# Two attentions in one software pipeline, packed stick-breaking sums, wide projections and a first unit in halves

**Profiler page.** The page is one execution under the profiler, slowest core; times in us unless marked ns, Lnnn a source line. Parts: engine busy times, 40 slices in busy tenths (PEclk is TensorE's granted clock), DMA queues, the critical chain, the costliest instruction groups (busy, mean ns, idle before and its releaser), DMA issues.

```text
span 1040.7 us, 16579 instructions
## 1 busy us (share of the span) xinstructions
PE 1031.5 (99%) x5978; PEld 886.6 (85%) x5978; DVE 715.1 (69%) x1139; ACT 576.6 (55%) x859; POOL 1.0 (0%) x8
## 2 busy tenths in 40 slices
PE   9999999999999999999999999999999999999997
PEld 7999888788888888898878888888998878888886
DVE  6897569687766656578676766665678668555664
ACT  5655675674645444464565545444568657444541
POOL 0000000000000000000000000000000000000000
PEclk9999999999999999999999999999999999999999
DMA  8845445455565556546424755555354336665541
GB/s 287 297 166 181 142 142 177 155 182 194 177 206 184 200 189 235 170 157 221 140 85 142 245 198 184 193 185 193 127 192 162 122 122 204 205 206 193 183 141 41
DMA packets 53656, 185.34 MB, mean 178 GB/s; under 512 B 5968, under 2 KB 9184, under 8 KB 53600
## 3 DMA queue, kind: packets, MB, share of 16 engines
q1 hardware_dynamic: 52544, 183.51, 51.7%
q10 hardware_dynamic: 1056, 1.06, 0.3%
HBM read 183.48 MB, written 1.07 MB: 177 GB/s over the span
## 4 chain that ended last, share of the span: by engine, by line
PE 97%; DVE 1%; DMA 0%; ACT 0%; issue 0%; SPq 0%; DVEq 0%; ACTq 0%
PE ps L425 21%; PE ps L427 20%; PE ps L426 20%; PE ps L828 15%; PE ps L831 8%; PE ps L517 3%; PE ps L596 2%; PE ps L803 2%; PE ps L620 1%; PE ps L806 1%; PE ps L502 1%; PE ps L500 1%; PE ps L501 1%; DMA raw<-stream 0%; PE ps L1052 0%; PE ps L1010 0%
## 5 line engine op out<-in xcount | busy, mean ns | idle before, releaser
L1569 DVE TENSOR_TENSOR wlo<-raw,whi 128x1024 fp32r<-128x1024 f32 x339 | 411.6, 1222 | 162.2 <-ACT whi L1124 158.8
L1124 ACT ACTIVATE whi<-raw 128x1024 fp32r<-128x1024 f32 x339 | 354.1, 1057 | 187.1 <-PE ps L427 124.4
L425 PE MATMUL ps<-whi,y_hi 128*128 128x512 f32 (+1 forms) x524 | 206.2, 393 | 0.0
L426 PE MATMUL ps<-wlo,y_hi 128*128 128x512 f32 (+1 forms) x524 | 203.6, 388 | 0.0
L427 PE MATMUL ps<-whi,y_lo 128*128 128x512 f32 (+1 forms) x524 | 203.5, 388 | 0.0
L828 PE MATMUL ps<-hT,whi 128*128 128x512 f32 x696 | 173.8, 392 | 0.0
L828 PEld LDWEIGHTS ps<-hT,whi 128*128 128x128 f32 x696 | 126.3, 189 | 23.4
L427 PEld LDWEIGHTS ps<-whi,y_lo 128*128 128x128 f32 x524 | 98.4, 188 | 20.6
L425 PEld LDWEIGHTS ps<-whi,y_hi 128*128 128x128 f32 x524 | 98.5, 188 | 19.3 <-issue 0.5
L426 PEld LDWEIGHTS ps<-wlo,y_hi 128*128 128x128 f32 x524 | 98.6, 188 | 18.5
L831 PEld LDWEIGHTS ps<-hT,wlo 128*128 128x128 f32 x696 | 94.9, 190 | 6.8
(11 more groups left out here) (255 smaller groups left out, 1055.6 us busy)
## 6 DMA issues: line engine op xcount, KB each, us to landing
raw<-stream SPq DMA_DIRECT2D x339, 512.0 KB, 4.0
x<-x_in SPq DMA_DIRECT2D x2, 512.0 KB, 3.8
arena<-scratch ACTq DMA_DIRECT2D x1, 1024.0 KB, 11.5
arena<-rb SPq DMA_DIRECT2D x1, 1024.0 KB, 6.8
bm<-decay SPq DMA_DIRECT2D x1, 1024.0 KB, 6.8
out<-arena SPq DMA_DIRECT2D x4, 256.0 KB, 2.1
cst<-const SPq DMA_DIRECT2D x1, 906.0 KB, 9.2
arena<-gfin SPq DMA_DIRECT2D x1, 512.0 KB, 5.8
```

The lines of the kernel that those rows point to most:

```text
L425: pe.matmul(o, a[0], b[0], start=start, stop=False)
L426: pe.matmul(o, a[0], b[1], start=False, stop=False)
L1124: act.activation(whi[:, u % RING, :], raw[:, u % RAW, :], ACT.Copy).then_inc(sem("hi_done"), 1)
L1569: dve.tensor_tensor(wlo[:, u % RING, :], raw[:, u % RAW, :], whi[:, u % RING, :].bitcast(F32), ALU.subtract).then_inc(sem("lo_done"), 1)
```

**Timings so far.**

| what | value |
|---|---|
| time, median of 3 runs | 1042.75 us (1042.2 to 1042.91) |
| profiled execution | 1042.52 us, its span 1040.7 us |
| TensorE (PE) busy | 1031.5 us, 99% of the span |
| PE's share of the chain that ended last | 97% |
| VectorE (DVE) busy | 715.1 us, 69% |
| ScalarE (ACT) busy | 576.6 us, 55% |
| granted TensorE clock, mean | 0.998 |
| first matmul of a weight unit starts | 10.64 us |
| all waits of PE that the profile names | 2.8 us, in five places |
| start to start, matmuls of 512 columns | 0.23 us |
| start to start, matmuls of 256 columns | 0.12 us |
| last VectorE operation of the chain starts | 1037.08 us, 0.55 us long |

**Reference program.**

```python
# layer 1: cb, cc, ch are 512-wide column blocks of h @ w_in
y_conv = cb * _short_conv(cc * ch, conv_w[l])
bias = rel_bias[_t5_bucket(t[None, :, None] - idx)]          # top-k attention

def fox_attention(q, k, v, log_f):                           # layer 2, "forget gate"
    ...
        s = jnp.einsum('bqhd,bkhd->bhqk', qb, k).astype(jnp.float32) * scale
        s = s + cq[..., :, None] - cum[..., None, :]
        mask = k_pos[None, :] <= q_pos[:, None]
        p = jax.nn.softmax(jnp.where(mask, s, -jnp.inf), axis=-1)
        return jnp.einsum('bhqk,bkhd->bqhd', p.astype(v.dtype), v)

def chunked_relpos_attention(q, k, v, rel_bias):             # layer 2
    ...
    s = jnp.einsum('bcqhd,bckhd->bhcqk', qc, kb).astype(jnp.float32) * scale
    s = s + bias[None, :, None]
    p = jax.nn.softmax(jnp.where(valid, s, -jnp.inf), axis=-1)
    out = jnp.einsum('bhcqk,bckhd->bcqhd', p.astype(v.dtype), vb)

def stick_breaking_attention(q, k, v):                       # layer 3
    ...
        log_beta = jax.nn.log_sigmoid(z)
        log_keep = jnp.where(mask, jax.nn.log_sigmoid(-z), 0.0)
        suffix = lax.cumsum(log_keep, axis=3, reverse=True) - log_keep
        a = jnp.where(mask, jnp.exp(log_beta + suffix), 0.0)
        return jnp.einsum('bhqk,bkhd->bqhd', a.astype(v.dtype), v)
```

**Patch.**

- `cc`, `ch`, `cb` (convolution) and `fq`, `fk` (forget-gate queries and keys), 20 units, are computed in the form of the MLP up units. Each half of a job (2 units) takes a pair of banks; ScalarE copies the crossed half out, and VectorE adds it (and, for `fq` and `fk`, scales the result in one more operation).
- The forget-gate attention starts three units later, and its last three steps share the places of the first three steps of the chunked attention: 15 places on PE in place of 18.
- The stick-breaking sums of heads 0 and 1 stand in one place with the scores of the next pair, which use other banks: 6 places in place of 8.
- Unit 0 of the stream is loaded, rounded and subtracted in halves. ScalarE normalizes the first token tile, the bias-table matmul (`t5_ps`) stands after the first transposes with its operands loaded early, and the warm-up matmuls are 16 at the start in place of 14, 2 and 5.
- The last tile of the output is scaled in parts of 640 columns (VectorE) and 384 columns (ScalarE, in two passes) in place of 512 and 512, and the stored parts are those.
- The order of the first four units of each output projection changes in the stream, its wait on the forget-gate result is split, the rotation of the latent queries is done in two halves, and unused constants are dropped.

```diff
-WARM = (14, 2, 5)
+WARM = 16
...
 BRANCHES = (0, 2, 1)
+WIDE = ("cc", "ch", "cb", "fq", "fk")
...
-        steps_ab = {(14 + n, 1): [(1, n)] for n in range(-1, 8)}
-        steps_ab.update({(23, 0): [(2, -1)], (23, 1): [(2, 0)], (24, 0): [(2, 1)]})
+        steps_ab = {(17 + n, 1): [(1, n)] for n in range(-1, 5)}
+        steps_ab.update({(23, 0): [(1, 5), (2, -1)], (23, 1): [(1, 6), (2, 0)], (24, 0): [(1, 7), (2, 1)]})
         for n, at in enumerate(((25, 1), (26, 0), (26, 1), (27, 0), (27, 1), (28, 0))):
             steps_ab[at] = [(2, n + 2)]
+        steps_ab_v = {at: [s for s in steps_ab[at] if s not in ((1, 5), (2, -1))] for at in steps_ab}
+        steps_ab_v.update({(22, 1): [(1, 5)], (24, 1): [(2, 2)], (25, 1): ()})
         steps_cd = {(24 + (n + 1) // 2, (n + 1) % 2): [(3, n)] for n in range(-1, 8)}
-        SB_SCORES = {8: 0, 11: 1, 14: 2, 17: 3}
-        SB_SUMS = {u + 2: p for u, p in SB_SCORES.items()}
+        SB_SCORES = {8: 0, 10: 1, 13: 2, 17: 3}
+        SB_SUMS = {10: 0, 13: 1, 16: 2, 19: 3}
+        SB_BANK = (W0, W2, W0, W0)
...
+        def wide_part(name, h):
+
+            n = wide_no[name, h]
+            store = flat_hS if JOBS[name]["u0"] < JOBS["mlp0"]["u0"] else att
+            b = 2 * ((pair_of[name] + h) % 2)
+            return n, ps[:, b:b + 2, 0:S], ps[:, b:b + 2, S:2 * S], c3(store[:, n % 2 * 512:n % 2 * 512 + 512], a=2)
...
+            sp.dma_start(raw[:, 0, 0:512], stream[0, :, 0:512]).then_inc(sem("ld_half"), 16)
             sp.dma_start(sml[:], small).then_inc(sem("id_in"), 16)
...
-            for u in range(RAW):
+            sp.dma_start(raw[:, 0, 512:UNIT], stream[0, :, 512:UNIT]).then_inc(sem("ld0"), 16)
+            sp.dma_start(cst[0:32, C_OH:N_CONST], const[0:32, C_OH:N_CONST]).then_inc(sem("relb_in"), 16)
+            sp.dma_start(stat[0:32, 232:240], relb).then_inc(sem("relb_in"), 16)
+            for u in range(1, RAW):
                 load(u, u)
-            sp.dma_start(cst[:, P:N_CONST], const[:, P:N_CONST]).then_inc(sem("c_in"), 16)
-            sp.dma_start(stat[0:32, 232:240], relb).then_inc(sem("relb_in"), 16)
+            sp.dma_start(cst[:, P:C_OH], const[:, P:C_OH]).then_inc(sem("c_in"), 16)
...
+                if n in WIDE:
+                    pairs += [((n, h), ("wide", wide_no[n, h] + 1)) for h in range(2)]
+                elif n in by_vector:
                     pairs.append((n, ("evac_v", evac_v_no[n])))
...
+                if name in WIDE:
+                    if k % 2 == 0:
+                        j["bank"] = pair_free((name, k // 2))
+                    o = ps[:, j["bank"] + k % 2, :]
+                    pe.wait_ge(sem("hi_done"), u + 1)
+                    for kt in range(KT):
+                        pe.matmul(o, whi[:, u % RING, kt * P:(kt + 1) * P], hTw[:, kt, :], start=kt == 0, stop=False)
+                    pe.wait_ge(sem("lo_done"), u + 1)
+                    for kt in range(KT):
+                        m = pe.matmul(o[:, 0:S], wlo[:, u % RING, kt * P:(kt + 1) * P], hT[0][:, kt, :], start=False,
+                                      stop=kt == KT - 1)
+                    m.then_inc(sem("used"), 1)
+                    if mid is not None:
+                        mid()
+                    return
...
-                    pe.wait_ge(sem("n_x"), t + 1)
+                    pe.wait_ge(sem("n_x" if t else "n_x0"), 1)
                     for k in range(4):
                         m = tr(ps[:, W0 + k, t * P:(t + 1) * P], x_n[:, t, k * P:(k + 1) * P])
                         if t == 1:
                             m.then_inc(sem("n_tr" if k % 2 else "f_tr"), 1)
-                    warm_up(WARM[t + 1])
+                pe.wait_ge(sem("relb_in"), 32)
+
+                pe.matmul(ps[0:8, 2, 0:384], stat[0:32, 232:240], cst[0:32, C_OH:C_OH + 384], start=True,
+                          stop=True).then_inc(sem("t5_ps"), 1)
 
             def second_turn():
 
...
-                pe.wait_ge(sem("lo_done"), u + 1)
-                for t in range(TT):
-                    for kt in (2 * k, 2 * k + 1):
-                        if t == 0:
-
-                            pe.wait_ge(sem("n_lo" if kt % 2 else "f_lo"), k + 1)
-                        c = (kt % 2) * 512
-                        m = three(ps[:, j["bank"] + t, :], h_all(kt, t), wsl(u, c, c + 512), kt == 0, False)
+                order = [(t, kt) for t in range(TT) for kt in (2 * k, 2 * k + 1)]
+                if k == 0:
+                    order = [(t, kt) for kt in range(2) for t in range(TT)]
+                else:
+                    pe.wait_ge(sem("lo_done"), u + 1)
+                for t, kt in order:
+                    if k == 0 and t == 0:
+
+                        pe.wait_ge(sem("lo_done" if kt else "lo_half"), 1)
+                    if t == 0:
+
+                        pe.wait_ge(sem("n_lo" if kt % 2 else "f_lo"), k + 1)
+                    c = (kt % 2) * 512
+                    m = three(ps[:, j["bank"] + t, :], h_all(kt, t), wsl(u, c, c + 512), kt == 0, False)
                 m.then_inc(sem("used"), 1)
 
...
-                    pe.wait_ge(sem("relb_in"), 16)
-
-                    pe.matmul(ps[0:8, W0, 0:384], stat[0:32, 232:240], cst[0:32, C_OH:C_OH + 384],
-                              start=True, stop=True).then_inc(sem("t5_ps"), 1)
+                    pe.wait_ge(sem("t5_row"), 1)
                 if u == 11:
...
-                if p >= 1:
-
-                    pe.wait_ge(sem("sb_a"), p)
-                else:
+                if p >= 2:
+
+                    pe.wait_ge(sem("sb_a"), 2 * p - 3)
+                if p == 0:
 
                     pe.wait_ge(sem("sb_c"), 1)
+                b = SB_BANK[p]
                 for j in range(2):
...
+            def wide_cross(name, h):
+                n, _, crossed_half, to = wide_part(name, h)
+                act.wait_ge(sem("used"), JOBS[name]["u0"] + 2 * h + 2)
+                if n >= 2:
+
+                    act.wait_ge(sem("wide"), n - 1)
+                act.activation(to, crossed_half, ACT.Copy).then_inc(sem("w_cross"), 1)
+
...
+            act.wait_ge(sem("n_rq"), 1)
+            act.activation(y_end[:, 0, 0:512], x[:, 0, 0:512], ACT.Copy, scale=stat[:, 6:7]).then_inc(sem("n_x0"), 1)
...
-            for b in range(4):
+            act.wait_ge(sem("ld_half"), 16)
+            act.activation(whi[:, 0, 0:512], raw[:, 0, 0:512], ACT.Copy).then_inc(sem("hi_half"), 1)
+            first_hi_x(0)
+            act.wait_ge(sem("ld0"), 16)
+            act.activation(whi[:, 0, 512:UNIT], raw[:, 0, 512:UNIT], ACT.Copy).then_inc(sem("hi_done"), 1)
+            first_hi_x(1)
+            hi(1)
+            first_hi_x(2)
+            first_hi_x(3)
+            act.activation(y_end[:, 0, 512:D], x[:, 0, 512:D], ACT.Copy, scale=stat[:, 6:7]).then_inc(sem("n_x0"), 1)
+            for b in (2, 3):
                 hi(b)
-                if b < 2:
-                    first_hi_x(2 * b)
-                    first_hi_x(2 * b + 1)
-                else:
-                    hi_x(0, b)
+                hi_x(0, b)
+            act.wait_ge(sem("t5_ps"), 1)
+            act.activation(t5_row, ps[0:8, 2, 0:384], ACT.Copy).then_inc(sem("t5_row"), 1)
+            act.wait_ge(sem("t5_row"), 1)
+            act.dma_start(scratch[:, 0:384], t5_row).then_inc(sem("t5_out"), 16)
             for u in range(4, LEAD):
                 hi(u)
...
+            act.wait_ge(sem("end_g"), TT)
+            act.wait_ge(sem("end_r"), TT)
+            v = y_end[:, 1, 640:D]
+            act.activation(v, v, ACT.Copy, scale=rs[:, 1:2]).then_inc(sem("end_p"), 1)
+            act.wait_ge(sem("end_q"), TT)
+            act.wait_ge(sem("end_p"), 1)
+            act.activation(v, v, ACT.Copy, scale=stat[:, 7:8]).then_inc(sem("y_last"), 1)
...
+            def wide_sum(name, dst, h, scale=None):
+
+                n, straight, _, crossed_half = wide_part(name, h)
+                dve.wait_ge(sem("w_cross"), n + 1)
+                dve.tensor_tensor(dst[:, 2 * h:2 * h + 2, :], straight, crossed_half, ALU.add).then_inc(sem("wide"), 1)
+                if scale is not None:
+                    dve.wait_ge(sem("wide"), n + 1)
+                    v = dst[:, 2 * h:2 * h + 2, :]
+                    m = dve.scalar_tensor_tensor(v, v, scale, rsB.unsqueeze(1).to_broadcast([P, 2, S]), ALU.mult, ALU.mult)
+                    if h == 1:
+                        m.then_inc(sem("evac_v"), 1)
+
...
-            lo(0)
+            def lo_half(c, ready, signal):
+                dve.wait_ge(sem(ready), 1)
+                dve.tensor_tensor(wlo[:, 0, c], raw[:, 0, c], whi[:, 0, c].bitcast(F32), ALU.subtract).then_inc(sem(signal), 1)
+
+            lo_half(slice(0, 512), "hi_half", "lo_half")
             first_lo_x(0)
+            lo_half(slice(512, UNIT), "hi_done", "lo_done")
             first_lo_x(1)
-            x_norm(0, 1)
...
-                for half in range(2):
```

(52 more changed lines are left out.)

122 lines of the change are left out of this document (67 added, 55 removed).

**Outcome.** The kernel needs nearly the same time, 0.3% less.

The changed kernel took 1039.34 us (median of 9 runs, 1039.03 to 1040.05) against 1042.36 us for the kernel before (median of 9 runs, 1042.17 to 1044.02): a ratio of 0.997, 95% interval 0.9961 to 0.9978. That is 3.0 us faster, 1039.0 us were forecast. The profiled execution of the changed kernel took 1039.85 us, in the upper part of its runs, with a span of 1038.1 us; the spans of the two traces differ by 2.6 us.

What follows compares the result with a forecast made beforehand. TensorE was taken as the bound, busy 99% of the span. Wide projections 1.6, start 0.9, bias-table matmul 0.7, places 0.9 and tail 0.3 us sum to 4.4 us, less 0.7 us of waits: 1039.0 us, range 1036.8 to 1041.5.

Steps and rivals of the forecast that it cites:

- TensorE bounds the kernel: Whole kernel: TensorE busy 99% of the span, so only its own sequence, the wait before the first unit and the tail count.
- The wide form saves 0.08 us a unit: Convolution and forget-gate projections: 2.79 us a unit in place of 2.87 us, twenty units give 1.6 us.
- The start gives 1.6 us: Before the first unit: halves of the first unit give 0.9 us, the bias-table matmul moved there 0.7 us.
- five fewer give 0.9 us: Attention steps between weight matmuls: leaving and returning costs an estimated 0.2 us a place, five fewer give 0.9 us.
- The tail gives 0.3 us: End of the kernel: splitting the last VectorE scaling with ScalarE gives 0.3 us.
- 0.7 us of new waits: Bank pairs emptied every two units and two softmax steps within half a unit: 0.7 us taken off the gain.
- the strongest way to be wrong: Merged attention steps near the forget-gate part's end: VectorE falls behind, PE waits 1.2 us at six steps, about 1045.5 us.

**Why the prediction was right in the sum and wrong in three of its terms.**

The kernel became 3.0 us faster (1042.36 to 1039.34 us), 1039.0 us were forecast from 1042.75 us. The main cause is the wide form of the five projections (16 matmuls a unit in place of 24, eight of them of 512 columns): with those 20 units put back in the narrow form the changed kernel took 1041.01 us, and its trace shows 0.94 us more in layer 1 and 0.65 us more in layer 2.

**TensorE bounds the kernel, and only its own sequence and the two ends count: right.** VectorE got 4.6 us and ScalarE 4.5 us more work in the two traces, and the kernel still became faster; PE's share of its span stayed 99%.

**The wide form saves 0.08 us a unit, 1.6 us in all: right.** 1.59 us were measured. The unit went from 2.87 us to 2.79 us. Both forms stream 6,144 columns; the wide one needs 16 matmuls for them, not 24. Matmuls of 256 columns started every 0.1196 us (5.74 us for 48) and those of 512 every 0.227 us, so one more matmul for the same columns costs 2 x 0.1196 - 0.227 = 0.012 us, and eight fewer save an estimated 0.10 us, against 0.08 us measured. Against 512 columns at 2.4 GHz, 0.213 us (the granted clock was 0.999 of that), each matmul here pays 0.014 us. The Trainium skill, "TensorE: Matmul & The Clock Gate", section "Wait — 56ns, not 53.3ns?", gives a fixed cost of about 2.5 ns per matmul in back-to-back matmuls; in this kernel, where every matmul has its own weight load, the trace shows 13 to 14 ns, and the trace decides.

**The start gives 1.6 us (0.9 us from loading and splitting the first unit in halves, 0.7 us from the bias-table matmul moved ahead of it): wrong, it was 0.23 us in the trace, up to the first matmul of the index scores (the indexer).** This step failed twice. First, the first weight matmul started at 10.16 us, not about 9.7 us: 0.48 us earlier than before. The forecast shortened the chain of rounding and subtracting by a half of each, and took for granted that nothing else stood behind it. The chain of waits of the changed kernel up to there:

```profile
7.38 0.73 ACT arena L1294
8.11 0.14 issue
8.24 1.06 PE ps L561 x8
9.31 0.74 PE ps L596 x2
10.05 0.11 issue
10.16 0.47 PE ps L443
```

The input, its normalization on ScalarE (L1294) and the transposes (L561) now set the start, not the weights, whose first low half VectorE has done at 9.34 us. The bias-table matmul (L596) stands in this chain but adds almost nothing: with it put back in its old place, and the input 0.11 us earlier, PE waited there until 10.06 us for the split of the transposed activations on ScalarE and VectorE. Besides, the input landed later: VectorE's first operation on it began at 4.13 us before, at 4.44 us in the changed kernel, and at 4.33 to 4.53 us in all seven traces with the new order of loads. From that operation to the first weight matmul 6.51 us passed before and 5.72 us after, 0.79 us less; the later landing took 0.31 us of it back. (There is one trace of before; whether the new order delays it was not tested.)

Second, what was won was given back at 29 us. TensorE came 1.4 us earlier to the third projection: its last matmul ahead of it started at 27.82 us after and at 29.25 us before. The PSUM banks that this projection takes still held an earlier result that ScalarE had to copy out, and ahead of that copy ScalarE had a rounding whose weights had not landed. After:

```profile
27.82 0.28 PE L445 MATMUL ps<-whi,hT 128*128 128x260 f32 x1
29.04 0.39 PE L443 MATMUL ps<-hT,whi 128*128 128x256 f32 x1 [0.93 <-ACT arena L1204]
29.26 0.28 PE L444 MATMUL ps<-hT,whi 128*128 128x256 f32 x1
```

Before:

```profile
27.53 1.01 ACT L1145 ACTIVATE arena<-ps 128x1024 f32<-128x1024 f32 x1
...
29.25 0.28 PE L427 MATMUL ps<-whi,hT 128*128 128x260 f32 x1
29.38 0.28 PE L425 MATMUL ps<-hT,whi 128*128 128x256 f32 x1
```

There the copy was done at 28.54 us, and TensorE came after that. That this is the cause was shown from three sides. With the bias-table matmul put back in its old place the kernel stayed nearly as fast (1039.57 us) and the wait vanished. With the copy moved ahead of the rounding, the wait vanished and the kernel took 1038.66 us, 0.7 us less, with all later work 1.2 us earlier in the trace. With both, the stretch up to the indexer was 0.90 us longer than with the copy alone moved, so the old place costs that much once nothing waits. With the copy moved, the indexer started 1.40 us earlier than in the kernel before (42.45 and 43.85 us): the forecast 1.6 us were nearly there to be had, and ScalarE's order kept them back.

**A place (a point between two weight units at which small matmuls of an attention stand) costs 0.2 us, five fewer give 0.9 us: wrong as a rule, half right in size.** The new tables, with the little else that changed there, gave 0.49 us in layer 2 with the projections narrow on both sides (296.60 to 296.11 us), and 0.01 us in layer 3 (the old stick-breaking tables gave 293.18 us there, the new ones 293.17 us). The 0.32 us against 0.23 us from which the price was taken was the way into one place, that of the bias-table matmul with its 32 rows; the places that were put together saved less. A place of stick-breaking sums, 384 columns each, starts 0.17 us after weight matmuls of 384 columns that themselves follow each other every 0.17 us, so the two that were put together saved nothing. Of the attention's three places each saved 0.11 us (0.33 us over the three, read from the starts of the weight matmuls). The other 0.2 us of layer 2's gain is another thing: a step of the chunked attention that started 0.54 us after the last weight matmul, because VectorE had not finished with the scores of an earlier step, now starts after 0.32 us, since that softmax was put ahead in VectorE's order. The two parts of the change also hang together: with the old tables the wide form would have saved 0.23 us in layer 2 in place of 0.65 us, as TensorE then stands idle 0.28 us for the forget-gate sums, which costs it 0.36 us, and keeps that late step.

**The tail gives 0.3 us: wrong, it cost 0.1 us.** The last token tile was scaled in 640 columns on VectorE and 384 on ScalarE in place of twice 512 on VectorE. From the last matmul to the end were 6.36 us before, 6.46 us after, and 6.31 us with the old tail put back. The timeline of ScalarE and VectorE of the changed kernel at the end:

```profile
1033.92 0.61 ACT L1625 ACTIVATE arena<-arena,stat 128x384 f32<-128x384 f32 x1
...
1034.38 0.61 DVE L2386 TENSOR_SCALAR arena<-arena,stat 128x640 f32<-128x640 f32 x1
1034.63 0.62 ACT L1628 ACTIVATE arena<-arena,stat 128x384 f32<-128x384 f32 x1
```

VectorE scales 640 columns in 0.61 us; ScalarE needs 0.61 and 0.62 us for 384 columns, twice, and ends at 1035.25 us, 3.61 us after the last matmul. VectorE alone, with the old tail put back, ended 3.75 us after it (1034.14 + 1.00 us, last matmul 1031.39 us), so the arithmetic did become 0.14 us shorter. But the end hangs on SyncE, which issues the last two stores one behind the other in 0.81 us, and starts with the first part. Its timeline in the changed kernel, and then with the old tail:

```profile
1035.02 0.81 SPq L435 DMA_DIRECT2D out<-arena  x2
```

```profile
1034.71 0.81 SPq L432 DMA_DIRECT2D out<-arena  x2
```

That is 3.38 us after the last matmul in the changed kernel and 3.32 us with the old tail: the first part grew from 512 to 640 columns, and the split of the second part has nothing to shorten. The rest of the 0.15 us is in the stores themselves, which landed 2.2 to 2.3 us after their issue (320 and 192 KB) and 2.0 to 2.2 us with the old tail (256 KB each). The Trainium skill, "ScalarE: Activation LUTs", section "What ACT_TABLE_LOAD costs", gives 0.28 us plus 0.833 ns per element for an operation with one per-partition operand, which would be an estimated 0.60 us for 384 columns; the trace agrees.

**0.7 us of new waits: right in size, wrong in place.** The forecast expected them from bank pairs emptied every two units and from two softmax steps in half a unit. Neither showed a wait in the trace after, so VectorE didn't fall behind at the shared steps, which had been named as the strongest way to be wrong (1.2 us at each of six steps). The wait was 0.9 us at the start, as told above.

**Not priced: the rotation in halves.** The prediction left it out. With the rotation of the latent queries back in one piece, TensorE waited 0.3 us for them again and the stretch with layer 3's mixer was 0.50 us longer. So the sum came out near in good part by luck, as errors offset each other: the start gave 1.4 us less than forecast, places and tail 0.8 us less, the rotation 0.5 us more; and the 0.7 us taken off for waits, which the measured start already holds, make up most of the rest. By the traces the gain was 2.6 us against 3.7 us forecast. The medians differ by 3.0 us, as the profiled execution was among the slower ones of the changed kernel.

**What to carry to other kernels.**

When a change makes the bound engine arrive earlier, look up when each buffer that it next needs was free in the trace before: whatever slack stood there (here 0.84 us, a copy done at 28.54 us for a matmul at 29.38 us) is the most that can be won until that order is changed too, and less comes of it if the buffer then gets free later: here the copy ended at 28.98 us, and the matmul came 0.34 us earlier. On an engine that serves several consumers in program order, put the operation that frees a buffer ahead of one that may still have to wait for a load. Between kernels that keep the bound engine busy throughout, compare the times between the same instructions: stretches repeated within 0.04 us here behind the first 45 us, where single executions of the changed kernel lie up to 1.0 us apart.

**What the runs showed that was not expected.**

- One and the same load of the weight stream, the one that ScalarE waited for ahead of the copy, took 5.43 to 6.36 us (chain of waits) in four kernels with the same code up to there, and the wait at 29 us followed it, 0.3 to 1.2 us. Loads of the stream took 3.8 us in the median over the changed kernel. So the 0.9 us of the wait are those of one execution. The times of these four kernels spread over 1.0 to 1.6 us, those of the three without the wait over 0.3 to 0.4 us; but the kernel before, without it too, spread over 1.9 us, so this wait is not the only thing that varies.
- A wait costs more than its idle time. In the four kernels that waited 0.3 to 1.2 us, the stretch from the first weight matmul to the indexer less the named wait was 32.5 us; in the one without the wait (the copy moved ahead) it was 32.26 us. The starts of the matmuls hold the difference. In the changed kernel 27.82 to 29.04 us are 1.22 us where 0.12 us is usual, 1.10 us more, of which the profile calls 0.93 us idle, since a record of 0.28 us reaches beyond the usual start of the next. The next matmul then starts 0.22 us later in place of 0.12 us. Together that is 1.20 us, what moving the copy gave.
